# Half of a gap's TensorE work is moved behind the first two picks of the following group

**Profiler page.** One profiled execution on the slowest core, in us unless ns is written; L12 is line 12 of the kernel. 1 busy time (PEld: TensorE's weight loads), 2 busy tenths in 40 slices (PEclk: granted clock), 3 DMA queues, 4 the chain that ended last, 5 costly groups with the idle time before them and its releaser, 6 DMA issues.

```text
span 2442.7 us, 19610 instructions
## 1 busy us (share of the span) xinstructions
PE 1891.5 (77%) x5282; PEld 830.8 (34%) x5282; DVE 1675.6 (69%) x3760; ACT 556.4 (23%) x1384; POOL 1532.8 (63%) x1562
## 2 busy tenths in 40 slices
PE   7888887797777667797677789788778777777776
PEld 2443444353322212343333334345323222322222
DVE  0347897877998446656868769877788885644444
ACT  1431333222211002212312222422212221111111
POOL 2005577667777346756766746775777777677773
PEclk9999899898999668898899899998999999999999
DMA  9959999999999999999999999999999999999997
GB/s 337 388 177 357 354 388 390 405 396 390 409 409 409 366 393 378 392 369 407 410 404 408 404 375 385 389 391 345 389 410 409 409 409 409 389 409 409 409 409 304
DMA packets 299043, 939.90 MB, mean 385 GB/s; under 512 B 33764, under 2 KB 47432, under 8 KB 298936
## 3 DMA queue, kind: packets, MB, share of 16 engines
q0 software_dynamic: 222496, 809.28, 84.4%
q1 hardware_dynamic: 74376, 127.39, 14.3%
q10 hardware_dynamic: 2064, 2.00, 0.2%
HBM read 936.55 MB, written 2.00 MB: 384 GB/s over the span
## 4 chain that ended last, share of the span: by engine, by line
DMA 31%; DVE 25%; PE 20%; POOL 10%; issue 7%; ACT 3%; SPq 0%; DVEq 0%; ACTq 0%; POOLq 0%
DMA vbuf<-in_peer_v_dram,eidx 13%; DVE ubuf L2261 12%; DMA ubuf<-in_peer_u_dram,eidx 10%; PE ysum L1348 7%; POOL ubuf L2318 5%; POOL vbuf L2318 5%; PE bank L1048 5%; DMA wring<-in_w_mod_dram 4%; DMA wring<-in_w_in_dram 3%; PE bank L1271 2%; PE bank L1310 2%; DVE acc L2254 2%; PE bank L987 1%; DVE scratch L2186 1%; DVE scratch L2138 1%
## 5 line engine op out<-in xcount | busy, mean ns | idle before, releaser
L1348 PE MATMUL ysum<-vbuf,diag 128*128 128x512 f32 x2412 | 1214.8, 640 | 371.8 <-DMA vbuf<-in_peer_v_dram,eidx 226.1
L2261 DVE CUSTOM_DVE_ANT_0 ubuf<-ubuf,h_bank 128x1024 f32<-128x1024 f32 x768 | 909.2, 1219 | 304.9 <-DMA ubuf<-in_peer_u_dram,eidx 298.3
L2318 POOL DMA_INDIRECT vbuf<-in_peer_v_dram,eidx x768 | 764.6, 996 | 449.6 <-PE ysum L1348 250.7
L2318 POOL DMA_INDIRECT ubuf<-in_peer_u_dram,eidx x768 | 754.9, 983 | 407.7 <-issue 199.7
L1348 PEld LDWEIGHTS ysum<-vbuf,diag 128*128 128x128 f32 x2412 | 449.6, 201 | 1092.7 <-DMA vbuf<-in_peer_v_dram,eidx 540.1
L1735 ACT ACTIVATE act_dot<-dot 128x4 f32<-128x4 f32 x192 | 39.4, 205 | 1104.6 <-DVE dot L2261 1102.1
L1746 ACT ACTIVATE diag<-ident,coef 128x128 f32<-128x128 f32 x603 | 207.5, 393 | 231.7 <-DVE coef L2266 159.0
L2254 DVE SCALAR_TENSOR_TENSOR acc<-vbuf,coef,acc 128x1024 f32<-128x1024 f32 x159 | 204.0, 1283 | 65.0 <-DMA vbuf<-in_peer_v_dram,eidx 55.8
L1048 PE MATMUL bank<-wring,hT 128*128 128x512 f32 (+1 forms) x424 | 190.7, 601 | 27.2 <-DMA wring<-in_w_in_dram 26.2
L1048 PEld LDWEIGHTS bank<-wring,hT 128*128 128x128 f32 x424 | 80.5, 196 | 124.8 <-issue 82.6
L2266 DVE TENSOR_TENSOR coef<-act_dot,gates 128x4 f32<-128x4 f32 x192 | 31.3, 163 | 124.6 <-ACT act_dot L1735 124.6
(11 more groups left out here) (300 smaller groups left out, 1277.2 us busy)
## 6 DMA issues: line engine op xcount, KB each, us to landing
wring<-in_w_mod_dram SPq DMA_DIRECT2D x60, 512.0 KB, 13.6
wring<-in_w_in_dram SPq DMA_DIRECT2D x40, 512.0 KB, 10.7
wring<-in_w_out_dram SPq DMA_DIRECT2D x30, 512.0 KB, 10.8
wring<-in_peer_w_q_dram SPq DMA_DIRECT2D x26, 512.0 KB, 12.0
ubuf<-in_peer_u_dram,eidx POOLq DMA_INDIRECT x768, 9.7
vbuf<-in_peer_v_dram,eidx POOLq DMA_INDIRECT x768, 9.7
ubuf<-in_w_mod_dram SPq DMA_DIRECT2D x22, 512.0 KB, 11.6
vbuf<-in_w_mod_dram SPq DMA_DIRECT2D x14, 512.0 KB, 11.5
```

Source lines behind the costliest of these rows:

```text
L1348: mm = pe.matmul(ysum[:, b, :], diag[:, (n - 1) % DIAGS, :], vbuf[:, pick % V_SLOTS, 512 * b:512 * b + 512], start=first and r == rows[0], ...
L2261: dve.tensor_tensor_reduce(ubuf[:, n % U_SLOTS, :], ubuf[:, n % U_SLOTS, :], h2_bank[:, :, :].rearrange("p b n -> p (b n)"), 1.0, 0.0, ALU ...
L2318: pool.indirect_dma_start(buf[:, n % slots, :], None, rows, bass.IndirectOffsetOnAxis(eidx[:, t % 2, p:p + 1], 0))\
```

**Starting point.**

| what | value |
| --- | --- |
| time, median of 3 (lowest to highest) | 2449.87 us (2447.9 to 2450.02) |
| profiled execution: time, span | 2444.46 us, 2442.7 us |
| PE busy / DVE busy / ACT busy / POOL busy | 1891.5 / 1675.6 / 556.4 / 1532.8 us |
| DMA moved, mean rate | 939.90 MB, 385 GB/s |
| share of the gathers' queue in 16 engines' span | 84.4% |
| chain that ended last: DMA, DVE, PE, POOL, issue, ACT | 31%, 25%, 20%, 10%, 7%, 3% |
| mean granted TensorE clock | 0.924 of full speed |

**Computes.**

```python
def peer(h, w_q, subkeys, u_tab, v_tab):      # 8 heads x 16 picks = 128 picks per token
    q = (xt @ w_q).reshape(T, PEER_HEADS, 2, PEER_HALF)
    s = jnp.einsum('thpd,hpnd->thpn', q, subkeys)
    s1, i1 = lax.top_k(s[:, :, 0], PEER_TOPK)
    s2, i2 = lax.top_k(s[:, :, 1], PEER_TOPK)
    ...                                        # 16 best of 16 x 16 sums: eidx, gates
    a = jnp.einsum('td,thkd->thk', xb, u_tab[eb])
    coef = gb * jax.nn.gelu(a)
    return jnp.einsum('thk,thkd->td', coef, v_tab[eb])

def trunk_layer(x, mods, P, l, ctx):
    h = rmsnorm(x, P['norm1'][l]) * (1 + sc1) + sh1
    mix, new = token_mix(h, P, l, ctx)         # w_in, conv | attention | retention | pooling, w_out
    x = x + g1 * mix
    h = rmsnorm(x, P['norm2'][l]) * (1 + sc2) + sh2
    x = x + g2 * peer(h, ...)
```

**Modification.** Each group becomes two entries in the list, half 0 and half 1. Where the estimated TensorE time of a gap is over 6 us, the beats up to half of that time stand ahead of half 0, and the others between half 0 and half 1; in other gaps all beats still stand ahead of both. On VectorE half 0 holds the first two dot products. On TensorE it holds the additions of those of the previous group's first two picks that TensorE has. ScalarE's part, VectorE's additions and the coefficients stay in half 1. Which rows are VectorE's, the order of the beats among themselves, the buffers and the issues of GpSimd are as before.

```diff
+HALVES = 2
+SPLIT_US = 6.0
...
         for i, gap in enumerate(deal(level)):
-            got += gap + [("groups", t, i, i + 1)]
+            pe = [loads(stage)[n][0] for stage, n in gap]
+            k = next((k for k in range(len(gap) + 1) if sum(pe[:k]) >= sum(pe) / 2), 0)
+            k = k if sum(pe) > SPLIT_US else len(gap)
+            got += gap[:k] + [("groups", t, i, 0)] + gap[k:] + [("groups", t, i, 1)]
...
+        def picks_of(half):
+
+            return range(G * half // HALVES, G * (half + 1) // HALVES)
...
-            def groups(t, lo, hi):
-
-                def group(i, first, last):
+            def groups(t, i, half):
+
+                def add(i, which, first, last):
                     rows = [r for r in range(G) if not on_vector(PICKS * t + G * i + r)]
                     for r in rows:
+                        if r not in which:
+                            continue
...
-                if lo <= 1 < hi:
-                    if t:
-
-                        pe.wait_ge(y_taken, nth("y_taken", t - 1))
-                    group(0, True, False)
-                for i in range(max(lo - 1, 1), hi - 1):
-                    group(i, False, False)
-                if hi == NG:
-                    group(NG - 1, False, True)
+                if i == 1 and half == 0 and t:
+
+                    pe.wait_ge(y_taken, nth("y_taken", t - 1))
+                if i:
+                    add(i - 1, picks_of(half), i == 1, False)
+                if i == NG - 1 and half == HALVES - 1:
+                    add(i, range(G), False, True)
...
                 def group(i):
-                    for r in range(G):
+                    for r in picks_of(half):
...
+                    if half < HALVES - 1:
+                        return
                     if i:
                         add_rows(i - 1)
```

More of the change, by code:

```diff
@@ L529, in vector_share @@
         if what == "groups":
+            if more[1] < HALVES - 1:
+                continue
             if more[0]:
                 share[i, more[0] - 1] = shares(pe, dve)[1]
-            if more[1] == NG:
+            if more[0] == NG - 1:
                 share[i, more[0]] = 1
@@ L1746, in group @@
                         act.activation(diag[:, (n - 1) % DIAGS, :], ident[:, :], ACT.Copy, scale=coef[:, i % 2, r:r + 1]).then_inc(diag_built, 1)
-                if lo == 0:
+                if i == 0 and half == 0:
                     for b in range(TAKEN):
@@ L1755, in groups @@
                         act.activation(h2_bank[:, b, :], h2[:, H2BUF[t], 512 * b:512 * b + 512], ACT.Copy).then_inc(h2_placed, 1)
-                for i in range(lo, hi):
+                if half == HALVES - 1:
                     group(i)
@@ L2267, in group @@
                     dve.wait_ge(coef_done, NG * t + i + 1)
-                if lo == 0:
+                if i == 0 and half == 0:
                     dve.wait_ge(h2_placed, TAKEN * (t + 1))
-                for i in range(lo, hi):
-                    group(i)
-                if hi == NG:
+                group(i)
+                if i == NG - 1 and half == HALVES - 1:
                     add_rows(NG - 1)
```

**Forecast.** Gathers set the pace in light gaps; in heavy gaps DMA idles while GpSimd waits for `v` buffers. Of about 40 us idle DMA, 11 us was taken as gain: 2449.9 - 11 = 2439 us, range 2425 to 2451.

**Outcome.** New time over old: 1.0089, so slower.

The kernel after takes 2469.51 us (median of 4 runs, 2467.26 to 2474.49) against 2449.1 us: ratio 1.0089, 95% interval 1.0073 to 1.0104, so it is slower by 0.9%. The profiled execution took 2467.74 us, its span is 2465.9 us.

What follows compares the result with a forecast made beforehand.

Steps and rivals of the forecast that it cites:

- a beat that is heavy by itself can't be cut, so the query projection stays a block: TensorE's query projection, which waited 8.20 us for weights and then ran 11.49 us, was to stay whole.
- freed buffers make the stops shorter, and idle DMA comes back: Heavy gaps: up to two `v` and two `u` buffers freed earlier, shortening GpSimd's 250.7 us of stops on TensorE.
- The 11 us of gain that were counted from idle DMA: Heavy gaps: a quarter to a third of about 40 us of idle DMA comes back, 10 to 13 us.
- The stop was read as pure loss: GpSimd's stops on `v` buffers: mostly covered by transfers in flight; the part on the path is idle DMA, about 40 us.
- The way to the other side: VectorE's `u` waits, up to 3.2 us, delay beats behind half 0; in 6 gaps with nothing gained, 2469 us.

**Why the prediction was wrong.**

The prediction was 2439 us, range 2425 to 2451, with 0.65 for faster. The kernel took 2469.5 us against 2449.1.

**The main cause.** Four of the 43 split gaps hold the query projection of two tiles (below: the query gaps). The `v` buffer that the split frees early there lets GpSimd issue gathers while TensorE waits for a quarter of the query weights (512 KB), and the two share the DMA engines. With the split in just those four gaps the kernel took 2466.24 us against 2447.97 (+0.64%). Keeping the split there, but withholding the freed buffer from GpSimd until the gap's last query beat, brought it to 2453.4 us: 12.8 of the 18.3 us came back, though the time did not fall below that of the kernel before. In the traces, at the first of the two places, the quarter took 11.65 us from the release of its place to the matmuls that use it, 7.33 us in the kernel before and 6.47 us with the buffer withheld.

What each DMA queue moved in that time shows the crowding (packets, MB, share of 16 engines; q0 has the gathers, q1 this quarter and the weights behind it). The kernel after, 504.25 to 515.91 us:

```profile
q0 software_dynamic: 949, 3.47, 74.5%
q1 hardware_dynamic: 642, 1.25, 28.4%
```

With the buffer withheld, 505.44 to 511.91 us:

```profile
q1 hardware_dynamic: 793, 1.54, 63.9%
q0 software_dynamic: 187, 0.65, 28.0%
```

The Trainium skill, page "DMA: Bandwidth & Descriptors", section "Queues, rings and completion order", says that each DMA engine takes turns, a packet at a time, between the queues for which it has work; the trace is in keeping with that, since the same quarter comes sooner when the gathers' queue pauses (6.47 against 11.65 us). How the turns go between the two queues no run here shows.

**What the 17.8 us in the query gaps are made of.** The query gaps stand ahead of groups 24 and 25 of the first and the fourth tile. From the coefficients of group 23 to those of group 25 the kernel after needs 9.4 us more in the first tile and 8.4 us more in the fourth. In the fourth tile, the later weights are 3.1 us (11.33 - 8.20); the slower clock of the 20 matmul instructions behind them is 1.7 us (6.32 us, and 4.58 us with the buffer withheld); the additions of two rows of `v`, which now stand between the query beats, are 2 x 1.72 = 3.4 us. Together they are 8.2 us. With the buffer withheld 2.4 and 2.0 us of the two losses were left, and with dummy matmuls at these places of the kernel before, without the split, 2.2 and 2.0: so 6 to 7 us in each tile are crowding with what follows from it, and some 2 are order. With the buffer withheld the additions' full 3.4 us don't show, because the weights come sooner than in the kernel before (at the first place 6.47 against 7.33 us) and cover part of them.

**The step "a beat that is heavy by itself can't be cut, so the query projection stays a block" was false.** The chain's row of 52 matmul instructions, 11.49 us long, was what was left of four beats of 16, and the change cuts them after the second. The prediction read a row of the chain as one beat instead of counting its instructions against the beats in the code; so it took the four query gaps, where the split by itself cost 18.3 us, for places that the change leaves alone. The wait of 8.20 us for weights stood in the row just ahead of it, and the prediction put no price on its growing longer.

**The step "freed buffers make the stops shorter, and idle DMA comes back" was half right.** GpSimd's wait for TensorE did fall, from 250.7 to 214.8 us. But its wait for VectorE's additions rose from 20.1 to 50.4 us and that for the dot products from 75.5 to 88.3, so the three together went from 346.3 to 353.5 us. In 29 of the 43 split gaps the kernel's plan gives three of the four rows to VectorE, whose additions all stay in half 1. So TensorE's one row frees one buffer early, where up to two were counted, and a later issue then waits for VectorE; this reason is read from the plan and the waits, and no run tests it. The 11 us of gain that were counted from idle DMA did not come: with the 39 other gaps split alone, the kernel took 2451.45 us, 0.1 to 0.44% more than before.

**The stop was read as pure loss, and part of it was useful.** The prediction counted the part of GpSimd's stops that is on the path as idle DMA, so that a shorter stop could only help. In the first query gaps the stop of 4.66 us came just when TensorE's next weights were on the way; without it the gathers took bandwidth from a transfer on the path to bring rows that weren't on it. After that the queue stood still for 13.28 us anyway.

**The way to the other side** had the right size, 2469 us, by luck: it was to be VectorE waiting for `u` rows ahead of the beats. Those waits fell from 298.3 to 285.7 us, the longest from 3.2 to 3.0. That the delay of the additions on TensorE alone would cost it is refuted as well: dummy matmuls of the same length, whose sums nobody uses, at the same four places and without the split gave 2451.59 us, a ratio of 1.0012 with 1 inside its interval (0.9985 to 1.0039).

**What stays open.** Where the 0.27% of the 39 other gaps goes wasn't found: the profiles of single executions differ by 5 us and more in stretches where the kernels are alike. That the 20 slow matmuls follow from the longer idle time is read from the traces; no run held the weights late and the clock high. With the buffer withheld 5.4 us over the kernel before are left (ratio 1.0022, 0.9999 to 1.0045); the 2.0 to 2.4 us of the order at each of the two places would make most of them, but that is not shown.

**What to carry to other kernels.**

Before freeing a buffer earlier, ask what the freed buffer starts, and which transfer on the path is in flight at that moment: a prefetch queue that was held back by a late release may have been leaving the DMA engines to a load that a busy engine waits for. When transfers start earlier than they are needed, look for the one that has to come first, and let the queue wait for it. And count a row of the chain against the pieces in the code (52 instructions against beats of 16) before calling it indivisible.

**What the runs showed of the hardware.**

The cost of the late weights was larger than the lateness, and the difference is TensorE's clock. In the query gaps of the first tile TensorE waited twice for a quarter of the weights, and 20 matmul instructions followed the second wait. The kernel after (start us, us, what, in brackets the idle time before it and what ended it):

```profile
512.18 1.54 PE L1321 MATMUL bank<-hT,wring 128*128 128x256 f32 x4 [4.51 <-DMA wring<-in_peer_w_q_dram]
515.95 6.37 PE L1321 MATMUL bank<-hT,wring 128*128 128x256 f32 x20 [2.23 <-DMA wring<-in_peer_w_q_dram]
```

Its windows, of the wait, of the 20 instructions, and of two single microseconds among them (busy time and instructions of TensorE, its weight loads, VectorE, ScalarE and GpSimd, then granted clock, DMA share, GB/s):

```profile
504.00:516.00 12.00, 5.26 (x23) 3.71 (x21) 8.59 (x12) 0.99 (x3) 5.51 (x6) 0.87 1.03 406
515.95:522.30 6.35, 6.35 (x21) 5.32 (x22) 0.00 (x0) 0.38 (x1) 0.00 (x0) 0.71 0.84 323
...
518.00:519.00 1.00, 1.00 (x4) 0.82 (x3) 0.00 (x0) 0.38 (x1) 0.00 (x0) 0.50 1.01 393
...
520.00:521.00 1.00, 1.00 (x6) 0.89 (x5) 0.00 (x0) 0.00 (x0) 0.00 (x0) 1.00 0.87 330
```

And the same two stretches with the buffer withheld:

```profile
505.44:511.90 6.46, 4.55 (x20) 3.34 (x18) 3.95 (x8) 0.99 (x3) 3.07 (x4) 1.00 0.92 338
511.95:516.50 4.55, 4.55 (x21) 4.03 (x22) 4.32 (x5) 0.38 (x1) 3.63 (x4) 1.00 1.04 406
```

After idle times of 4.51 and 2.23 us with four instructions between them, the granted clock was 0.50, its level of 1.2 GHz, and came back to 1.00, its level of 2.4 GHz, within the 20 instructions: 0.71 over the stretch, and they took 6.37 us. With the buffer withheld the idle times were 1.70 and 0.26 us, the clock stayed at 1.00, and they took 4.58 us. By the clock alone 4.58 / 0.71 = 6.45 us would be expected, so it accounts for the difference. The DMA share says the rest: during the wait the engines were full in the kernel after (1.03, 406 GB/s) and had room with the buffer withheld (0.92, 338 GB/s), yet the weights came sooner in the second. A full DMA was here a sign of the wrong bytes.
